# The recurrence beside attention in tiles 0 and 7, with probabilities kept in the transposed rows

**Profile.** The page is one execution under the profiler, slowest core; times in us unless marked ns, Lnnn a source line. Parts: engine busy times, 40 slices in busy tenths (PEclk is TensorE's granted clock), DMA queues, the critical chain, the costliest instruction groups (busy, mean ns, idle before and its releaser), DMA issues.

```text
span 3963.5 us, 56271 instructions; the slowest of 8 cores (3945.4 to 3963.5 us)
## 1 busy us (share of the span) xinstructions
PE 3716.1 (94%) x18492; PEld 1536.1 (39%) x18492; DVE 1720.7 (43%) x2369; ACT 1483.8 (37%) x2244; POOL 370.7 (9%) x422
## 2 busy tenths in 40 slices
PE   6997889999889999999999999999999999989898
PEld 2433343344433344433443334433344333422243
DVE  2344645645454354534445254533445324522344
ACT  1124433332333322343224433255332554466410
POOL 1012211101110010000100010000100000100000
PEclk8998999999999999999999999999999999999999
DMA  8888679744895346643545334543345423321254
GB/s 232 271 293 280 216 230 296 216 159 148 284 294 179 120 146 234 187 159 123 150 149 175 107 117 154 160 149 97 118 154 159 141 87 103 128 80 60 85 152 135
DMA packets 187171, 666.68 MB, mean 168 GB/s; under 512 B 18832, under 2 KB 27024, under 8 KB 172432
## 3 DMA queue, kind: packets, MB, share of 16 engines
q1 hardware_dynamic: 178448, 654.70, 51.1%
q0 software_dynamic: 8448, 8.39, 1.6%
HBM read 596.96 MB, written 74.45 MB: 169 GB/s over the span
## 4 chain that ended last, share of the span: by engine, by line
PE 78%; DMA 6%; issue 6%; DVE 6%; ACT 3%; POOL 1%; DVEq 0%; SPq 0%; POOLq 0%; ACTq 0%
PE pbig L546 35%; PE pbig L564 18%; PE pbig L703 5%; PE pbig L472 5%; PE pbig L454 4%; DMA kT<-w_tiles 4%; PE pbig L475 3%; PE pbig L583 3%; PE pbig L598 1%; PE pbig L670 1%; DMA xTs<-xT 1%; ACT lxu L740 1%; DVE xres L886 1%; DVE xres L1024 1%; DVE xres L1060 1%
## 5 line engine op out<-in xcount | busy, mean ns | idle before, releaser
L546 PE MATMUL pbig<-xTs,ws 128*128 128x512 bf16 x7680 | 1746.1, 381 | 44.8 <-DVE hT L1013 33.3
L546 PEld LDWEIGHTS pbig<-xTs,ws 128*128 128x128 bf16 x7680 | 720.5, 98 | 1024.1 <-issue 220.3
L740 ACT ACTIVATE lxu<-pbig,biasT 128x512 bf16<-128x512 f32 (+3 forms) x1152 | 687.7, 648 | 601.6 <-PE pbig L454 596.1
L564 PE MATMUL pbig<-ws,hT 128*128 128x512 bf16 x3840 | 880.6, 382 | 4.5 <-DVE hT L1013 2.4
L1008 DVE SCALAR_TENSOR_TENSOR sg<-sg,pbig 128x512 f32<-128x512 f32 x480 | 329.5, 686 | 866.4 <-ACT sg L798 866.2
L798 ACT ACTIVATE sg<-pbig 128x512 f32<-128x512 f32 x480 | 284.3, 597 | 849.8 <-PE pbig L546 849.5
L564 PEld LDWEIGHTS pbig<-ws,hT 128*128 128x128 bf16 x3840 | 359.8, 98 | 494.4 <-issue 96.8
L1013 DVE TENSOR_TENSOR hT<-sg,pbig 128x512 bf16<-128x512 f32 x480 | 329.8, 687 | 316.5 <-PE pbig L546 299.5
L1024 DVE SCALAR_TENSOR_TENSOR xres<-pbig,xres 128x512 f32<-128x512 f32 x240 | 161.3, 681 | 452.2 <-PE pbig L564 451.1
L454 PE MATMUL pbig<-qT,kT 64*128 64x512 bf16 (+3 forms) x1152 | 216.0, 369 | 26.2 <-ACT lxu L740 24.7
L472 PE MATMUL pbig<-lxu,Vf 128*64 128x512 bf16 (+3 forms) x1152 | 225.7, 388 | 12.1 <-ACT Ov L746 7.1
(11 more groups left out here) (110 smaller groups left out, 1977.3 us busy)
## 6 DMA issues: line engine op xcount, KB each, us to landing
ws<-wscr SPq DMA_DIRECT2D x686, 512.0 KB, 3.5
Vf<-w_tiles SPq DMA_DIRECT2D x113, 1024.0 KB, 9.4
kT<-w_tiles SPq DMA_DIRECT2D x57, 1024.0 KB, 10.4
wscr<-ws SPq DMA_DIRECT2D x110, 512.0 KB, 6.4
xres<-x SPq DMA_DIRECT2D x8, 2048.0 KB, 11.9
out<-xres SPq DMA_DIRECT2D x32, 512.0 KB, 7.6
lnp<-ln_g SPq DMA_DIRECT2D x24, 512.0 KB, 6.3
lnp<-ln_b SPq DMA_DIRECT2D x24, 512.0 KB, 7.5
```

The costliest lines, as they stand in the source:

```text
L546: ins = pe.matmul(bank(b), lhsT=ws[:, sl, dc * 256 + (fc % 2) * 128:dc * 256 + (fc % 2 + 1) * 128], rhs=xT[:, par, dc, :], start=dc == 0, ...
L564: ins = pe.matmul(bank(tc), lhsT=hT[:, fc, tc * 128:(tc + 1) * 128], rhs=ws[:, sl, fcl * 512:(fcl + 1) * 512], start=fc == 0, stop=fc == 15)
L740: act.activation(out=Pt[:, w % 2, e, c0:T], in_=bank(4 + e)[:, c0:T], func=AF.Exp, scale=0.125, bias=biasT[:, j, 2 * c + e:2 * c + e + 1]) ...
```

**Starting point.**

| | before |
|---|---|
| time, median of 3 | 3976.29 us (3972.76 to 3979.03) |
| profiled execution: its own time | 3965.38 us |
| profiled execution: span of the slowest core | 3963.5 us |
| TensorE (PE) busy | 3716.1 us, 94% |
| VectorE (DVE) busy | 1720.7 us, 43% |
| ScalarE (ACT) busy | 1483.8 us, 37% |
| GpSimd (POOL) busy | 370.7 us, 9% |
| mean DMA traffic | 168 GB/s |
| granted TensorE clock, mean | 0.978 |
| chain that ended last: PE, DMA, DVE, ACT | 78%, 6%, 6%, 3% |

**Reference program.**

```python
x = layer_norm(ALPHA * x + 0.5 * swiglu(x, ffn1_w_gate, ffn1_w_up, ffn1_w_down), ln1_g, ln1_b)
z = x @ w_in                       # q, k, v of 8 heads of 64; lx, lg of 512; 8 forget logits
# forgetting attention: logit[t,s] = q_t.k_s/8 + sum_(s<j<=t) log_sigmoid(fg_j), s <= t
fox = forgetting_attention(q, k, v, fg)
u = causal_depthwise_conv(lx, conv_w, conv_b)            # 4 taps
r = sigmoid(u @ wa + ba); gi = sigmoid(u @ wx + bx)      # 8 blocks of 64
a = exp(-8 * r * softplus(-lam))
h_t = a_t * h_(t-1) + sqrt(1 - a_t**2) * (gi * u)_t      # recurrence along the sequence
lru = gelu(lg) * h
x = layer_norm(ALPHA * x + concat([fox, lru]) @ w_out, ln2_g, ln2_b)
x = layer_norm(ALPHA * x + 0.5 * swiglu(x, ffn2_w_gate, ffn2_w_up, ffn2_w_down), ln3_g, ln3_b)
```

**Change tried.**

`Pt` and `foxT` move out of `lxu` into the half of the transposed rows `xT` that belongs to the tile's own parity and is idle in its A stage. For tiles 0 and 7 `lru_u` and `lru_r` move into the layer-norm parameter buffer `lnp`, whose loads then wait for the last scan and come later in the stage (slot 22 instead of 6, and 40 instead of 20). With that, attention starts at step 2 in every tile, and tiles 0 and 7 run their recurrence beside it, a channel every 22 and every 40 steps. Gate matmuls borrow banks 4 and 5 between two attention units: they wait for the exponentials of the units before, and the next unit waits for the two tanh of the gates. In all stages, F included, the gates come 11 steps after the first convolution tap (`GATE`) instead of 7, and what follows them is later by as many; the scan comes 17 steps after it instead of 13.

```diff
@@ -67,9 +67,6 @@
     gel = sb("gel", [128, 4, T])
     lxu = sb("lxu", [128, 4 * (T + 3)])
     lx = lxu[:].rearrange("p (c n) -> p c n", c=4)
-    lxu16 = lxu[:].bitcast(BF16)
-    Pt = lxu16[:, 0:2048].rearrange("p (w e n) -> p w e n", w=2, e=2)
-    foxT = lxu16[:, 2048:4096].rearrange("p (c n) -> p c n", c=4)
     wtmp = lxu[:, 0:1024].rearrange("p (w c n) -> p w c n", w=2, c=4)
     lruT = sb("lruT", [128, 4, T], BF16)
     lnp = sb("lnp", [128, 2, D])
@@ -77,8 +74,6 @@
     xb = sg[:].rearrange("p a n -> p (a n)").bitcast(BF16).rearrange("p (w n) -> p w n", w=2)
     Ov = sb("Ov", [128, T])
     rs = sb("rs", [128, T])
-    lru_u = Ov
-    lru_r = rs
     lru_s = sb("lru_s", [128, T])
     lru_u16 = lru_s[:].bitcast(BF16)[:, 0:T]
     lru_g = sb("lru_g", [128, T])
@@ -121,8 +116,22 @@
             return kT[:, :, 3072:4096].bitcast(F32)
         return Vf[:, (8 + 8 * s_) * 512:(16 + 8 * s_) * 512].bitcast(F32).rearrange("p (a n) -> p a n", a=4)
 
-    def mixT(mc):
-        return foxT[:, mc, :] if mc < 4 else lruT[:, mc - 4, :]
+
+    def Pt(i):
+        return xT[:, i % 2, 0:4, :].rearrange("p (w e) n -> p w e n", w=2)
+
+    def foxT(i, c):
+        return xT[:, i % 2, 4 + c, :]
+
+    def mixT(i, mc):
+        return foxT(i, mc) if mc < 4 else lruT[:, mc - 4, :]
+
+
+    def lru_u(i):
+        return lnp[:, 0, 0:T] if i in (0, 7) else Ov[:]
+
+    def lru_r(i):
+        return lnp[:, 0, T:2 * T] if i in (0, 7) else rs[:]
 
 
     CAT = {("f", 0): 0, "in": 48, "out": 58, ("f", 1): 62}
@@ -382,7 +391,7 @@
     NJ = [4 * i + 4 for i in range(NT)]
     NU = [4 * n for n in NJ]
     U0 = [sum(NU[:i]) for i in range(NT)]
-    A_START = [64 if i in (0, 7) else 2 for i in range(NT)]
+    A_START = [2] * NT
     A_END = [90 if i == 0 else 184 for i in range(NT)]
     UT = [[A_START[i] + u * (A_END[i] - A_START[i]) // NU[i] for u in range(NU[i])] for i in range(NT)]
     FLUSH = [UT[i][-1] + 1 for i in range(NT)]
@@ -397,7 +406,17 @@
 
     def lru_t0(ph, i, c):
 
-        return 16 * c if ph == "A" else (56, 72, 152, 168)[c]
+        if ph == "A":
+            return (22 if i == 0 else 40) * c
+        return (56, 72, 152, 168)[c]
+
+    GATE = 11
+
+    def gates_before(i, u):
+
+        if i not in (0, 7):
+            return 4
+        return sum(lru_t0("A", i, c) + GATE <= UT[i][u] for c in range(4))
 
     def lru_tile(ph, i):
 
@@ -445,9 +464,13 @@
             w = U0[i] + u
             if u == 0:
                 pe.wait_ge(s_wd, 16 * i + 16)
-                pe.wait_ge(s_ge, 8 * i + 8)
+                wait_wfree(pe, i, 4)
+                wait_wfree(pe, i, 5)
             else:
                 pe.wait_ge(s_p, 2 * w)
+            if u == 0 or gates_before(i, u) > gates_before(i, u - 1):
+                if gates_before(i, u) > 0:
+                    pe.wait_ge(s_ge, 8 * i + 2 * gates_before(i, u))
             c0 = max(j - 4 * i, 0) * 128
             for e in range(2):
                 p = slice(64 * e, 64 * e + 64)
@@ -470,17 +493,19 @@
             c0 = max(j - 4 * i, 0) * 128
             for e in range(2):
                 pe.matmul(bank(6)[64 * e:64 * e + 64, c0:T], lhsT=vblk(j)[:, (2 * c + e) * 64:(2 * c + e + 1) * 64],
-                          rhs=Pt[:, w % 2, e, c0:T], start=j == 0, stop=j == NJ[i] - 1)
+                          rhs=Pt(i)[:, w % 2, e, c0:T], start=j == 0, stop=j == NJ[i] - 1)
             for e in range(2):
                 ins = pe.matmul(bank(7)[64 * e:64 * e + 64, c0:T], lhsT=Vf[:, VW - 64:VW],
-                                rhs=Pt[:, w % 2, e, c0:T], start=j == 0, stop=j == NJ[i] - 1)
+                                rhs=Pt(i)[:, w % 2, e, c0:T], start=j == 0, stop=j == NJ[i] - 1)
             ins.then_inc(s_pv, 1)
 
-        def lru_gates(i, c):
+        def lru_gates(i, c, t):
             g = 4 * i + c
-            if c == 0:
-                if i == 0:
+            if i in (0, 7):
+                if i == 0 and c == 0:
                     pe.wait_ge(s_wcast, 3)
+                pe.wait_ge(s_p, 2 * (U0[i] + sum(UT[i][u] < t for u in range(NU[i]))))
+            elif c == 0:
                 wait_wfree(pe, i, 4)
                 wait_wfree(pe, i, 5)
             else:
@@ -493,8 +518,8 @@
             li = lru_tile(ph, i)
             if li is not None:
                 for c in range(4):
-                    if t == lru_t0(ph, i, c) + 7:
-                        lru_gates(li, c)
+                    if t == lru_t0(ph, i, c) + GATE:
+                        lru_gates(li, c, t)
             if ph == "A":
                 for u in units_at(i, t):
                     qk(i, u)
...
@@ -732,12 +757,12 @@
             w = U0[i] + u
             if u == 0:
                 act.wait_ge(s_bias, i + 1)
-                act.wait_ge(s_lru, 4 * i + 4)
-                act.wait_ge(s_hs, 4 * i + 4)
+                if i not in (0, 7):
+                    act.wait_ge(s_lru, 4 * i + 4)
             c0 = max(j - 4 * i, 0) * 128
             for e in range(2):
                 act.wait_ge(s_s, 2 * w + e + 1)
-                act.activation(out=Pt[:, w % 2, e, c0:T], in_=bank(4 + e)[:, c0:T], func=AF.Exp, scale=0.125,
+                act.activation(out=Pt(i)[:, w % 2, e, c0:T], in_=bank(4 + e)[:, c0:T], func=AF.Exp, scale=0.125,
                                bias=biasT[:, j, 2 * c + e:2 * c + e + 1]).then_inc(s_p, 1)
 
         def out_copy(i, c):
@@ -751,15 +776,15 @@
                 act.wait_ge(s_lamc, 3)
             act.wait_ge(s_ga, 2 * g + 1)
             act.wait_ge(s_sc, g)
-            act.activation(out=lru_r[:], in_=bank(4), func=AF.Tanh, scale=0.5, bias=lamc[:, 8 + c:9 + c]).then_inc(s_ge, 1)
+            act.activation(out=lru_r(i), in_=bank(4), func=AF.Tanh, scale=0.5, bias=lamc[:, 8 + c:9 + c]).then_inc(s_ge, 1)
             act.wait_ge(s_ga, 2 * g + 2)
             act.wait_ge(s_lru, g)
             act.activation(out=lru_g[:], in_=bank(5), func=AF.Tanh, scale=0.5, bias=lamc[:, 12 + c:13 + c]).then_inc(s_ge, 1)
             act.wait_ge(s_ge, 2 * g + 1)
-            act.activation(out=lru_s[:], in_=lru_r[:], func=AF.Exp, scale=lamc[:, 4 + c:5 + c],
+            act.activation(out=lru_s[:], in_=lru_r(i), func=AF.Exp, scale=lamc[:, 4 + c:5 + c],
                            bias=lamc[:, 4 + c:5 + c]).then_inc(s_ae, 1)
             act.wait_ge(s_ae, 2 * g + 1)
-            act.activation(out=lru_r[:], in_=lru_r[:], func=AF.Exp, scale=lamc[:, c:c + 1],
+            act.activation(out=lru_r(i), in_=lru_r(i), func=AF.Exp, scale=lamc[:, c:c + 1],
                            bias=lamc[:, c:c + 1]).then_inc(s_ae, 1)
 
         def lru_root(i, c):
@@ -771,9 +796,9 @@
             li = lru_tile(ph, i)
             if li is not None:
                 for c in range(4):
-                    if t == lru_t0(ph, i, c) + 7:
+                    if t == lru_t0(ph, i, c) + GATE:
                         lru_acts(li, c)
-                    if t == lru_t0(ph, i, c) + 9:
+                    if t == lru_t0(ph, i, c) + GATE + 2:
                         lru_root(li, c)
             if ph == "A":
                 for u in units_at(i, t):
@@ -901,7 +926,8 @@
         def row_sums(i, c):
             dve.wait_ge(s_pv, U0[i] + (c + 1) * NJ[i])
             dve.wait_ge(s_fox, 4 * i + c)
-            dve.wait_ge(s_sc, 4 * i + 4)
+            if i not in (0, 7):
+                dve.wait_ge(s_sc, 4 * i + 4)
             dve.tensor_copy(out=rs[:], in_=bank(7)).then_inc(s_ovd, 1)
 
         def inverse(i, c, hf):
@@ -911,32 +937,35 @@
         def finish(i, c):
             dve.wait_ge(s_ri, 2 * (4 * i + c) + 2)
             dve.wait_ge(s_ova, 4 * i + c + 1)
-            dve.tensor_tensor(out=foxT[:, c, :], in0=Ov[:], in1=rs[:], op=ALU.mult).then_inc(s_fox, 1)
+            dve.tensor_tensor(out=foxT(i, c), in0=Ov[:], in1=rs[:], op=ALU.mult).then_inc(s_fox, 1)
 
         def conv(i, c, k):
             g = 4 * i + c
             if k == 0:
                 dve.wait_ge(s_hal, g + 1)
                 dve.wait_ge(s_wd, 16 * i + c + 1)
-                dve.wait_ge(s_fox, 4 * i)
+                if i in (0, 7):
+                    dve.wait_ge(s_ln, 4 * LN[1, i] + 4)
+                else:
+                    dve.wait_ge(s_fox, 4 * i)
                 dve.wait_ge(s_gu, g)
-                dve.tensor_scalar(out=lru_u[:], in0=lx[:, c, 0:T], scalar1=smallp[:, c * 4:c * 4 + 1],
+                dve.tensor_scalar(out=lru_u(i), in0=lx[:, c, 0:T], scalar1=smallp[:, c * 4:c * 4 + 1],
                                   scalar2=smallp[:, 16 + c:17 + c], op0=ALU.mult, op1=ALU.add).then_inc(s_cv, 1)
             else:
                 dve.wait_ge(s_cv, 4 * g + k)
-                dve.scalar_tensor_tensor(out=lru_u[:], in0=lx[:, c, k:k + T], scalar=smallp[:, c * 4 + k:c * 4 + k + 1],
-                                         in1=lru_u[:], op0=ALU.mult, op1=ALU.add).then_inc(s_cv, 1)
+                dve.scalar_tensor_tensor(out=lru_u(i), in0=lx[:, c, k:k + T], scalar=smallp[:, c * 4 + k:c * 4 + k + 1],
```

(23 more changed lines are left out.)

**Outcome.** The kernel now needs 0.59% more time.

The kernel after the change takes 1.0059 of the time of the kernel before, 95% interval 1.0036 to 1.0081, which is some 23 us more; undisturbed runs of it took 3996.44 to 4001.95 us.

What follows compares the result with a forecast made beforehand. The prediction took TensorE, busy for 94% of the span, as the bound: 16 (middle stages) + 8 (tile 0) + 3 (tile 7) = 27 us off 3976.3, some 3950 us, range 3928 to 3972.

Steps and rivals of the forecast that it cites:

- Four more steps of grace, half the gate waits come back: 16 us off: Middle stages: gates four steps later, 3.5 us grace; of 29.9 us gate waits about half return for hT; 16 us off.
- Tile 0, 8 us off: Tile 0: attention over 88 steps instead of 26; 7.2 us gate waits and part of 3.6 us for exponentials go.
- Tile 7, 3 us off: Tile 7: attention over 182 steps instead of 120; 23 us of waits removed, 20 us new from four recurrence channels.
- The strongest way to the other side: Tile 7 adds 40 us for 23 removed, late parameters cost 10, tile 0 wins nothing, middle waits move: about 4003 us.

**Why the prediction was wrong.**

- **The main cause.** The gates of the recurrence were moved four steps later in every stage, also in the six F stages (a feed-forward network beside the recurrence of the next tile), which needed no change for attention and recurrence to run side by side in tiles 0 and 7. There a chain of 8.5 us (tanh, exponentials, square root, GpSimd's product) hangs on each pair of gates, and VectorE, whose program has the chain's last steps ahead of the adds that free the down-projection banks, comes late to those adds. TensorE's idle time for these adds is 53.9 us, and the six F stages are 51 us longer. With this delay alone taken back, in the F stages, the kernel ran at 0.995 of the kernel before (3944.2 against 3963.2 us); put alone into the kernel before, it cost 52 us (4015.5 us).
- **"Four more steps of grace, half the gate waits come back: 16 us off" was the step that failed.** This term, for the later gates in the middle stages, had the wrong sign: the F stages lost 51 us, 67 us away from it. Three things were missed. First, the 29.9 us of gate waits in the middle lay almost all in two F stages (12.5 and 15.5 us), where VectorE also casts weights; 1.5 us of it belongs to tile 7 and was counted there once more. The other four F stages had 0.4 us to win between them, and they lost 34 us. Second, only the work ahead of the gates was weighed, and not the 8.5 us chain behind them. Third, the adds had almost no slack: in the profile before, in the F stage of tile 4, the first add freed its bank 0.8 us before TensorE wanted it, and the delay was four steps, 3.5 us. Even the two F stages with gate waits did not win: they went from 193.3 to 199.9 us and from 194.3 to 204.7 us, as the wait moved from the gates to the adds. Nor would the grace alone have paid: with the whole channel started four steps earlier, the gates waited 10 to 13 us in place of 24 to 25 us (cores 0 to 3), the waits for the adds were 3 to 5 us, and the F stages summed to 1066.9 us, against 1066.1 us before.
- **That a wait would move was foreseen, but not to the right place.** It was expected in front of the down projection, for the last tile of its input hT, and at most as large as the wait removed. Waits of down-projection matmuls for hT are 12.3 us, and those for the adds 53.9 us.
- **Tile 0, 8 us off: right in kind, too small.** The stage, with attention spread over it, went from 122.1 to 110.3 us, 11.8 us less. The 7.2 us at the gates went; the 3.6 us for exponentials stayed (3.4 us). The layer-norm parameters, which now load late, cost nothing: the projections behind the stage took 63.3 us, 63.7 before.
- **Tile 7, 3 us off: the net was near, its parts were not.** The stage is 5.5 us shorter. The wait for the copy of the attention output fell from 6.6 to 1.1 us, the 4.6 us at the gates fell to 0.5 us, and 3.8 us for hT, which had not been counted, went too. But the waits for exponentials did not end: they rose from 11.8 to 16.5 us, and the two tanh between attention units added 5.4 us in four waits of at most 1.3 us. The new waits were thus about 10 us in all and not 20, and the old ones were not removed as far as assumed.
- **The strongest way to the other side**, 4003 us, took the middle stages as neutral at worst and tile 7 as the loser. The loss came from the middle stages, and tile 7 won, so that its figure lies near the measured time is luck.
- **Rivals.** That attention beside the recurrence, or the new place of the probabilities, makes the loss is refuted by the kernel with only the F stages' gates put back, at 0.995. That late gates cost by themselves, as table loads or bank traffic among down-projection matmuls, is refuted: with the first gates of each half just as late, but the scans and the next channel placed behind the adds, the F stages sum to 1069.0 us, as before the change. That the eleven steps between convolution and gates cost is refuted too, by the 1066.9 us of the channel that starts four steps earlier.
- **What stays open.** The stage lengths of one profiled execution sum to some 34 us lost, the spans on another chip differ by 30 us (3986.7 against 3956.8 us), and the timed ratio of 1.0059 is 23 us, with 14 to 32 us in its interval. Part of this is what is counted: the time is that of the slowest core, and stages and spans are medians of cores. On the other chip the times of the slowest core differ by 25 us (medians of 3999.6 and 3974.3 us), in the same runs whose spans differ by 30 us. No run says where the rest lies.

**What to carry to other kernels.**

Before an operation is moved later in a schedule, follow what hangs on it to the end and look at which in-order engine will stand waiting for that chain, and in front of what: here the wait at the gates was visible and small, and the adds behind the chain had 0.8 us of slack. Split a sum of waits by stage before taking it as the gain, since a constant that serves all stages is paid in those that had no wait. And when a change needs a new offset in two stages, give the offset to those stages alone: that kernel ran at 0.995 of the kernel before.

**What the hardware showed beside this.**

A short stall can cost more than its idle time. In the F stage of tile 4 on the slowest cores the waits for the adds are 6.1 us, and the stage is 7.6 us longer (168.1 and 175.7 us from its first feed-forward matmul on). The granted clock over stretches around the first stall of 3.60 us (stretch and its length, then PE, PEld, DVE, ACT and POOL busy with counts, then the granted clock, the DMA share and GB/s):

```profile
2003.00:2014.00 11.00, 10.95 (x52) 4.89 (x50) 3.88 (x7) 6.06 (x7) 1.59 (x3) 1.00 0.43 151
2014.00:2018.00 4.00, 0.40 (x3) 0.14 (x2) 3.26 (x6) 0.00 (x0) 0.00 (x0) 0.89 0.42 133
2018.00:2022.00 4.00, 3.95 (x13) 1.52 (x13) 1.50 (x3) 0.00 (x0) 0.00 (x0) 0.69 0.00 0
2022.00:2030.00 8.00, 8.00 (x38) 3.64 (x38) 1.12 (x2) 5.97 (x7) 1.40 (x2) 1.00 0.40 131
```

Behind the wait the clock is 0.69 over 4 us, a mix of the levels 1.2 and 2.4 GHz, and twelve matmuls took 4.04 us where twelve others of the same line took 2.75 us: another 1.3 us. The first wait for the adds in each of the six F stages (3.2 to 7.7 us) was followed by such a stretch, at 0.50 to 0.67 over the next 4 us. Not every gap was: behind one of 3.33 us, which ended at 1063.0, the clock stayed at 1.00. The mean granted clock of the profiled cores fell from about 0.978 to 0.973. The Trainium skill, "TensorE: Matmul & The Clock Gate", section "HAM oscillation — how this bites in real kernels", describes that idle gaps bring the array back to the slow clock; the trace agrees for the 3.60 us gap, with the low clock right behind it.

ScalarE's switch of tables took no more than the load itself: the exponentials ended at 2007.27, the load ran from 2007.29 to 2008.57, and the square root began at 2008.59.
